# Four column strips for the samples' v sums, their routing ahead of the expert stage, and larger reads of G

**Profiler page.** The page is one execution under the profiler, slowest core; times in us unless marked ns, Lnnn a source line. Parts: engine busy times, 40 slices in busy tenths (PEclk is TensorE's granted clock), DMA queues, the critical chain, the costliest instruction groups (busy, mean ns, idle before and its releaser), DMA issues. The chain is left out here.

```text
span 5091.2 us, 79448 instructions
## 1 busy us (share of the span) xinstructions
PE 4157.7 (82%) x30616; PEld 3540.1 (70%) x30616; DVE 3136.0 (62%) x5966; ACT 1473.9 (29%) x2720; POOL 1363.4 (27%) x862
## 2 busy tenths in 40 slices
PE   6956494855899999999979654858568999999998
PEld 5945484755789867777779444847457888777776
DVE  2065535597798887744421646346967978887444
ACT  2131211238432222222222312113493322222221
POOL 2300011200003577623322001112000045875232
PEclk9976787889999999999989657879799999999999
DMA  3211001203558999979721100012035599999797
GB/s 107 64 50 38 2 11 43 71 24 138 174 154 291 352 363 354 349 259 315 277 76 59 64 15 2 13 41 78 34 149 170 151 315 351 360 375 322 269 313 253
DMA packets 460938, 871.26 MB, mean 171 GB/s; under 512 B 223072, under 2 KB 279200, under 8 KB 456704
## 3 DMA queue, kind: packets, MB, share of 16 engines
q1 hardware_dynamic: 350080, 465.13, 28.0%
q0 software_dynamic: 110592, 402.70, 21.2%
HBM read 805.56 MB, written 61.58 MB: 170 GB/s over the span
## 5 line engine op out<-in xcount | busy, mean ns | idle before, releaser
L2104 PE MATMUL ps<-w_split,c_split 128*128 128x512 f32 x4608 | 1108.9, 394 | 0.0
L153 PE MATMUL ps<-x_split,w_split 128*128 128x384 f32 (+1 forms) x3104 | 1026.4, 331 | 91.7 <-PEq L129 53.9
L2104 PEld LDWEIGHTS ps<-w_split,c_split 128*128 128x128 f32 x4608 | 853.7, 188 | 277.3 <-issue 108.9
L155 PE MATMUL ps<-x_split,w_split 128*128 128x384 f32 (+1 forms) x3104 | 1005.5, 324 | 0.0
L154 PE MATMUL ps<-x_split,w_split 128*128 128x384 f32 (+1 forms) x3104 | 1004.7, 324 | 0.0
L153 PEld LDWEIGHTS ps<-x_split,w_split 128*128 128x128 f32 x3104 | 589.9, 190 | 218.2 <-issue 119.6
L154 PEld LDWEIGHTS ps<-x_split,w_split 128*128 128x128 f32 x3104 | 590.6, 190 | 4.1
L155 PEld LDWEIGHTS ps<-x_split,w_split 128*128 128x128 f32 x3104 | 589.2, 190 | 0.0
L2033 ACT CAST w_split<-arena 128x1024 fp32r<-128x1024 f32 x256 | 268.7, 1050 | 1074.0 <-PE ps L2104 1073.4
L2197 DVE CUSTOM_DVE_ANT_0 arena<-arena 128x1024 f32<-128x1024 f32 x384 | 467.0, 1218 | 106.7 <-DMA arena<-pk_u_rows,rows_sb 81.2
L2066 POOL DMA_INDIRECT arena<-pk_u_rows,arena x128 | 174.7, 1365 | 1179.1 <-DVEq L2262 1025.7
(11 more groups left out here) (394 smaller groups left out, 6140.8 us busy)
## 6 DMA issues: line engine op xcount, KB each, us to landing
arena<-pk_u SPq DMA_DIRECT2D x256, 512.0 KB, 7.2
arena<-pk_v SPq DMA_DIRECT2D x256, 512.0 KB, 6.3
g_scratch<-arena SPq DMA_DIRECT2D x24, 2048.0 KB, 6.3
arena<-g_scratch SPq DMA_DIRECT2D x128, 384.0 KB, 8.4
arena<-w_in SPq DMA_DIRECT2D x28, 1024.0 KB, 5.3
arena<-pk_wq SPq DMA_DIRECT2D x16, 1024.0 KB, 6.4
arena<-cache_k SPq DMA_DIRECT2D x32, 256.0 KB, 2.7
arena<-cache_v SPq DMA_DIRECT2D x32, 256.0 KB, 3.6
```

Of the source, the lines that this page charges most:

```text
L153: pe.matmul(out, lhi, rhi, start=(n == 0), stop=False)
L155: last = pe.matmul(out, llo, rhi, start=False, stop=(n == len(terms) - 1))
L2104: done = pe.matmul(ps[:, 1 + 2 * j + n, :], c_of[hc], vs[:, s, hv, n * 512:(n + 1) * 512], start=first and m == 0, stop=last and m == 2, s ...
```

**Timings so far.**

| what | value |
|---|---|
| time, median of 3 runs | 5086.79 us (5078.88 to 5088.81) |
| the profiled execution's own time | 5093.05 us |
| its span | 5091.2 us |
| mean granted clock of TensorE | 0.898 |
| busy: TensorE, VectorE, ScalarE, GpSimd | 82%, 62%, 29%, 27% |
| u and v rows moved by the software queue | 402.70 MB |
| DMA packets under 512 B | 223072 of 460938 |
| second layer, before the expert stage: ScalarE's longest wait for the load of u | 11.6 us |
| second layer, 3820 us to the end: VectorE's waits for the read of G | 10.3 us in 6 |

**Task.**

```python
def peer_ffn(xn, wq, keys, u_tab, v_tab):          # 576 tokens, D = 1024, 16384 experts
    q = (xb @ wq).reshape(TB, PK_HEADS, 2, PK_HALF)              # 8 heads, 2 halves of 128
    s = jnp.einsum('thcd,hcnd->thcn', q, keys)                   # 128 keys per half
    sv, si = lax.top_k(s, PK_TOPK)                               # 16 best of each half
    cand = sv[:, :, 0, :, None] + sv[:, :, 1, None, :]           # 256 pairs per head
    cidx = si[:, :, 0, :, None] * PK_NKEYS + si[:, :, 1, None, :]
    tv, ti = lax.top_k(cand, PK_TOPK)                            # 16 best pairs per head
    eidx = take_along_axis(cidx, ti)                             # 128 experts per token
    gate = jax.nn.softmax(tv)
    act = jax.nn.gelu(jnp.einsum('td,tjd->tj', xb, u_tab[eidx]))
    return jnp.einsum('tj,tjd->td', gate * act, v_tab[eidx])
```

**Modification.** The samples' dot products already used both halves of the partitions; now four strips of 32 columns are used in their v sums too, 16 quads instead of 32, one in every third block from block 41. Their two halves of the partitions hold partial sums, which are folded by a copy and an addition in blocks 91 to 93. The samples' keys are ranked in the query and key stage, two halves of the queries on two halves of the partitions, and the rest of their routing runs in the stage that builds G. Inside that stage the first two blocks of u and v are loaded too. In the expert stage only tile 0 is routed, in blocks 0 to 15, and the dots begin at block 10. G is read four blocks at a time into two buffers. ScalarE makes the high part of c, and VectorE its low part after the next dot.

```diff
@@ query and key stage
+                            if c >= 2 and c % 2 == 0:
+                                late_keys(c // 2 - 1, step)
...
+                    def late_keys(h, step):
+                        v, n, sc = lists[:, 0, h], lists[:, 1, h].bitcast(U32), kept[LATE][:, h]
+                        st.did((lambda: dve.max(v[:, 0:8], sc),
+                                lambda: dve.max_index(n[:, 0:8], v[:, 0:8], sc),
+                                lambda: dve.match_replace(sc, v[:, 0:8], sc, -3.0e38),
+                                lambda: dve.max(v[:, 8:16], sc),
+                                lambda: dve.max_index(n[:, 8:16], v[:, 8:16], sc))[step]())
@@ stage that builds G, VectorE
-                        onehots(n - 1, 8, 8)
+                        for m in range(4):
+                            onehots(n - 1, 8 + 2 * m, 2)
+                            if n:
+                                late(4 * (n - 1) + m)
                     dve.wait_ge(t_out, 3)
-                    onehots(2, 0, 16)
+                    onehots(2, 0, 6)
+                    late(8)
+                    onehots(2, 6, 10)
+                    dve.wait_ge(late_turned, 1)
+                    st.link(dve.tensor_copy(rowid_t[LATE][:, 0:SAMP], ps[:, 1, 0:SAMP]))
@@ stage that builds G, SyncE
+                    with sp.Fori(0, NTG // 2 - 1) as it:
+                        stores(it)
+                    sp.wait_ge(route_ready, 3)
+                    for e in range(2):
+                        sp.dma_start(u_raw[:, e], uv[e]).then_inc(first_in, 16)
+                        sp.dma_start(v_raw[:, e], vv[0, e]).then_inc(first_in, 16)
+                    stores(NTG // 2 - 1)
+                    sp.wait_ge(first_in, 64)
@@ expert stage, plan
-            ROUTE_AT = (0, 13)
-            DOTS_AT = ((30, 49), (49, 89))
-            SUMS_AT = (55, 95)
-            ACT_AT = (50, 90)
+            DOT_PLAN = ((0, 10, 16, 4), (0, 16, 34, 60), (1, 34, 43, 28), (1, 43, 90, 100))
+            SUMS_AT = (41, 95)
+            PACE = (3, 1)
+            QUADS = (16, 32)
+            ACT_AT = (34, 90)
+            FOLD_AT = 91
@@ expert stage, SyncE
+                    def load_g(g, s):
+                        sp.dma_start(Gt[s].rearrange("p g e t -> p g (e t)"),
+                                     gd[:, :, bass.ds(g * 4, 4)].rearrange("p g e t -> p g (e t)")).then_inc(g_in[s], 16)
...
+                    def quarter(g, s, last=False):
+                        loads(g * 2)
+                        loads(g * 2 + 1)
+                        if not last:
+                            sp.wait_ge(c_steps, g * 12 + 6)
+                            load_g(g + 1, 1 - s)
@@ expert stage, ScalarE
+                    def c_hi_of(b, s):
+                        act.wait_ge(c_steps, 3 * b + 7)
+                        if b >= 2:
+                            act.wait_ge(o_done, b - 1)
+                        act.copy(cs[:, s, 0], gh[:, s]).then_inc(c_steps, 1)
...
                             gelu(b + 1, (b + 1) % 2)
+                            c_hi_of(b + 1, (b + 1) % 2)
...
+                        if b == FOLD_AT:
+                            act.wait_ge(half_free, 1 + 2 * QUADS[0])
+                            act.dma_start(near_x[LATE][lower], x_sb[upper, LATE, :]).then_inc(folded_in, 16)
@@ expert stage, TensorE
-                        for g in range(2 + 2 * k):
-                            done = pe.matmul(ps[32 * g:32 * g + 32, 7, :], spread[:, s, g], v_got[:, s, g, n * 512:(n + 1) * 512],
+                        for g in range(4):
+                            done = pe.matmul(ps[32 * g:32 * g + 32, 7, :], spread[:, s, g], v_got[s][:, g, n * 512:(n + 1) * 512],
                                              start=True, stop=True, skip_group_check=True)
@@ expert stage, VectorE
-                        dve.wait_ge(c_steps, 3 * b + 7)
-                        if b >= 2:
-                            dve.wait_ge(o_done, b - 1)
-                        dve.tensor_copy(cs[:, s, 0], gh[:, s]).then_inc(c_steps, 1)
+                    def c_lo_of(b, s):
                         dve.wait_ge(c_steps, 3 * b + 8)
                         dve.tensor_tensor(cs[:, s, 1], gh[:, s], cs[:, s, 0].bitcast(F32), ALU.subtract).then_inc(c_steps, 1)
...
+                        if b == FOLD_AT + 2:
+                            dve.wait_ge(folded_in, 16)
+                            dve.wait_ge(half_free, 1 + 2 * QUADS[0])
+                            nr.did(dve.tensor_tensor(x_sb[lower, LATE, :], x_sb[lower, LATE, :], near_x[LATE][lower], ALU.add))
+                            nr.did(dve.memset(x_sb[upper, LATE, :], 0.0))
```

More of the change, by code:

```diff
@@ L372, in _ @@
                     def _(pool):
-                        for h in range(2):
-                            pool.tensor_copy(x_split[:, h * XW + KC * TOK:(h + 1) * XW], C("ones")).then_inc(lo_ready, 1)
+                        pool.tensor_copy(x_split[:, 2 * XW:2 * XW + CH], C("ones")).then_inc(lo_ready, 1)
                         for g in range(2):
@@ L1616, in _ @@
                 def _(pool):
-                    for h in range(2):
-                        pool.tensor_copy(x_split[:, h * XW + KC * TOK:(h + 1) * XW], C("ones")).then_inc(cat_ready, 1)
+                    pool.tensor_copy(x_split[:, 2 * XW:2 * XW + CH], C("ones")).then_inc(cat_ready, 1)
                     for g in range(D // WCH):
@@ L1819, in _ @@
                             turn(n + 1)
+                    pe.wait_ge(late_rows, 1)
+                    for p in (lower, upper):
+                        last = pe.matmul(ps[p, 1, 0:SAMP], l_row[p, 0], C("id64")[p], start=True, stop=True, skip_group_check=True)
+                    last.then_inc(late_turned, 1)
                 @block.scalar
@@ L1999, in loads @@
                             load_v(k, e)
-                        sp.wait_ge(c_steps, k * 6)
-                        load_g(k, s)
+                    def quarter(g, s, last=False):
[4 more added lines that the diff above has]
+                            load_g(g + 1, 1 - s)
+                    load_g(0, 0)
                     for e in range(2):
-                        load_u(0, e)
-                        load_v(0, e)
-                    load_g(0, 0)
+                        sp.sem_inc(u_in[e], 16)
+                        sp.sem_inc(v_in[e], 16)
                     sp.sem_inc(c_steps, 6)
-                    loads(1, 1)
+                    load_g(1, 1)
+                    loads(1)
                     sp.dma_start(near_x[0], t["ffn_row"][L].broadcast_to([P, D])).then_inc(row_in, 16)
-                    with sp.Fori(0, 4) as i:
+                    with sp.Fori(0, BLOCKS // 8 - 1) as i:
                         for s in range(2):
[L2011 to L2019, removed]
+                            quarter(i * 2 + (1 + s), (1 + s) % 2)
+                    quarter(BLOCKS // 4 - 1, 1, last=True)
                 @block.scalar
@@ L2074, in fetch_v @@
                             pool.wait_ge(half_done, 2 * (q - 1))
-                        for g in range(strips(q)):
-                            tok = 32 * g + q % 32
-                            pool.indirect_dma_start(v_got[:, q % 2, g], None, v_rows,
-                                                    bass.IndirectOffsetOnAxis(ap=rowid_t[LATE if q < 32 else 0][:, tok:tok + 1], axis=0)
+                        for g in range(4):
+                            tok = token_of(q, g)
+                            pool.indirect_dma_start(v_got[q % 2][:, g], None, v_rows,
+                                                    bass.IndirectOffsetOnAxis(ap=rowid_t[LATE if q < QUADS[0] else 0][:, tok:tok + 1], axis=0)
                                                     ).then_inc(f_v[q % 2][g], 16)
-                    pool.wait_ge(k_routed, 2)
-                    pool.wait_ge(packed, 48)
                     for b in range(BLOCKS):
+                        if b == 30:
+                            pool.wait_ge(k_routed, 1)
                         fetch_u(b + 1)
@@ L2109, in half @@
                         if n == 0:
-                            pe.wait_ge(spread_done, i * 2 + (32 * k + s + 1))
-                            for g in range(2 + 2 * k):
-                                seen = layer * (512 if g < 2 else 256)
-                                pe.wait_ge(f_v[s][g], seen + (i * 16 + (16 + (256 * k if g < 2 else 0))))
-                        pe.wait_ge(half_free, i * 4 + (64 * k + 2 * s + n + 1))
-                        for g in range(2 + 2 * k):
-                            done = pe.matmul(ps[32 * g:32 * g + 32, 7, :], spread[:, s, g], v_got[:, s, g, n * 512:(n + 1) * 512],
+                            pe.wait_ge(spread_done, i * 2 + (QUADS[0] * k + s + 1))
+                            for g in range(4):
+                                pe.wait_ge(f_v[s][g], layer * (8 * sum(QUADS)) + (i * 16 + (16 + 8 * QUADS[0] * k)))
```

(50 more changed lines are left out.)

269 lines of the change are left out of this document (165 added, 104 removed).

**After the run.** Run time went down by 1.4%.

The kernel after takes 5014.1 us (median of 4 runs, 5007.47 to 5019.28) against 5086.2 us (median of 4), a ratio of 0.986 with a 95% interval of 0.9843 to 0.9877: 72 us less. Its profiled execution took 5016.14 us, with a span of 5014.3 us and a mean granted clock of 0.892; the span is 76.9 us shorter than that of before.

A forecast was written before the change was run, and what follows sets the result against it. The expert stage was taken as bound by TensorE. By layer 37 + 12 + 10 + 3 - 11 - 4 = 47 us, so 94 us for two layers, from 5086.8 to about 4993 us, range 4962 to 5025 us.

The forecast's parts named there:

- A quad costs 2.33 us of TensorE with two strips or four: Expert stage: strips run side by side, so a quad of sums costs about 2.33 us with two strips or four.
- These 37 us come off the path by themselves: Expert stage: 32 two-strip quads become 16 four-strip ones, taking 16 x 2.33 = 37 us off TensorE's path in each layer.
- Reads of G four blocks at a time: Expert stage: G asked for three blocks ahead, in pieces twice as long, saves 12 us a layer.
- The first loads of u and v, moved ahead: Start of expert stage: loading these blocks in the stage before returns about 10 us of ScalarE's 11.6 us wait.
- ScalarE's making of c's high part: Expert stage: ScalarE takes VectorE's copy for c, which neither engine has on the path; no gain was counted.
- The strongest slower case of the prediction: Expert stage: ScalarE's wait for VectorE's product idles TensorE 1 us in some 100 blocks a layer; 200 us back, about 5190 us.
- Ranking the samples' keys early: Stage that VectorE ends, ahead of the expert stage: 8 x 5 added operations of about 0.285 us cost 11 us a layer.
- the rest of the routing: Stage that builds G: the samples' other routing runs beside ScalarE's gating; 4 us allowed for it and its last waits.
- 37 + 12 + 3 forecast: Expert stage, per layer: strips 37, reads of G 12, samples' routing leaving VectorE's full first blocks about 3 us.

**Why the prediction held in its total, and where its steps failed.**

The kernel got 72 us faster (5086.2 to 5014.1 us); 94 us were forecast, with a range that held the time. The main cause of the gain is that the samples' v sums take 16 quads of four column strips instead of 32 quads of two (a quad is one round of sums beside a block, on two or four strips at once), together with gathers that are spread over more blocks so that the shorter blocks can be fed. With two strips put back alone, the expert stage of each layer grew by 36.0 and 34.8 us and the time was 5081.3 us. With the old times of the gathers put back alone it grew by 58 and 61 us and the time was 5132.4 us.

1. *A quad costs 2.33 us of TensorE with two strips or four, so 16 quads fewer are 37 us a layer.* Right in its mechanism and its size where the gathers are spread: 35 us measured. A block with a quad of four strips takes 10.66 us after, and was 10.64 us with two strips before. The Trainium skill, page "TensorEngine Tiling (Array Packing)", section "Key Properties", says that different tiles can load weights and multiply in parallel; the trace agrees, with a half of 8 matmuls in 1.00 us on the chain, where one of 4 took 0.98 us.

2. *These 37 us come off the path by themselves.* This is the step that failed most, and the total hid it by luck: the plan of the gathers was part of the same change, but the prediction gave it no role in earning the 37 us. The prediction named gathers that fill the DMA only as what delays reads of G. In blocks 55 to 86 the kernel before moved, in each block, two v gathers, 3.2 u gathers and the loads of one u and one v block, 0.524 MB each, and 0.197 MB of G: 3.97 MB. In 10.64 us that is 373 GB/s, and the trace shows 380 and 370 in two stretches of 100 us in the middle, at a DMA share of 1.02 and with TensorE busy for over 99% of the time. There was hardly anything to spare on either. The strips would shorten the mean block to 9.47 us, which asks for 419 GB/s. The strips alone gave 344 to 355 GB/s, TensorE idle for a tenth of the time, an expert stage 14 us longer than before and 5118.95 us in all. When half of the samples' v gathers were left out of that kernel, 3.45 MB a block or 364 GB/s, the stage fell by 50 us to 1206 us, where the 37 us had it. In the kernel after the dots start at block 10 instead of 30 and a quad comes in every third block: in blocks 44 to 88 it asks for 3.06 MB a block in 9.09 us, 337 GB/s, and the trace shows 315 to 349 from 4300 to 4600 us with TensorE busy all the time. In this kernel it is the early routing that has the samples' rows ready for dots at block 10; no run started the dots early without it, so whether its 17 us a layer are needed is open.

   The Trainium skill, page "DMA: Bandwidth & Descriptors", section "Measured (HBM→SBUF, 128 partitions, SWDGE, issued from GpSimd)", has 425 GB/s for a 16 MB load with the other core idle and 341 for one of 1 MB. No stretch of 50 us that was read in these traces passed 390 GB/s with this mix of gathers and loads of 512 KB, and with four gathers of v in a row it was about 350; the measurements decide, and 425 was not reached here.

3. *Reads of G four blocks at a time are worth 12 us a layer.* Mis-sized: with G read by two blocks again the expert stage grew by 4.6 and 3.2 us. The 17.6 us in the chain of before were a read that shared the DMA with gathers (381 GB/s at a share of 1.02 while it ran). With the thinner gathers small reads cost less, though three of 12 to 14 us still stood in the chain; that it is the thinner gathers which made the difference was not tested by itself.

4. *The first loads of u and v, moved ahead, are worth 10 us a layer.* Mis-sized: with these loads put back at the start of the expert stage, 3.1 us were lost ahead of it and 1.0 to 1.5 us, about the noise, in it. Of the 11.6 us for which ScalarE waited, 7.9 us passed before its load was even issued, while the last write of G was under way, and that wait stays. Only 3.5 us were the load.

5. *ScalarE's making of c's high part is off the path.* Missed: with the copy back on VectorE the expert stage was 6.5 and 4.5 us longer, and the time 5032.6 us. The blocks in which VectorE ranks keys were no slower for it. In the second layer 1.5 us were lost among the blocks with dots of the samples (with the copy on VectorE, 12 blocks from 3963.49 to 4064.69 us took 101.2 us, where 12 plain ones take 99.7), and 3.0 us around the first two quads (7 blocks took 70.9 us against 67.9 after), where VectorE makes dots, sums and low parts between late gathers. The strongest slower case of the prediction, that ScalarE's wait for VectorE's product would cost 1 us in each of 100 blocks, did not occur.

6. *Ranking the samples' keys early costs 11 us and the rest of the routing 4 us a layer.* The first was right, 9.8 us (151.5 to 161.4). The second was mis-sized: 7.1 and 8.1 us. Without the early routing both stages were back at 151.8 and 178 us. VectorE makes the one-hots that ScalarE gates, and some 17 us of work among them (20 rankings of 0.41 us, 7 operations on 1024 elements of 1.22 us) reached ScalarE in part.

   The waits of ScalarE in this stage of the second layer, before (engine, line, releaser: us, times, longest):

```profile
ACT arena L1831 <- DVE arena L1864: 15.3, 5, 4.6
```

   and after:

```profile
ACT arena L1863 <- DVE arena L1899: 21.7, 9, 4.6
```

   That is 6.4 us more of waiting for one-hots, the most of the 8.1 us; the rest was not traced.

In the sum by layer, 47 us were forecast and 37 are found: the expert stage gave 52 us (37 + 12 + 3 forecast, 52 found), of which 35 are the strips, 4 the reads of G, 5 c's high part and about 7 are not assigned to one edit. That 52 stands on both sides is luck: 8 us too much for the reads of G were made up by 5 for a copy that was put at nothing and by what is not assigned. These are costs of taking one edit out of the whole, and they need not add up, as the strips show, which lose 14 us alone. Outside the expert stage the early loads gave 2.7 ahead of it instead of 10, and the early routing took 17.5 instead of 15.

What was not separated is how much of the loss with strips alone is a limit of the DMA and how much the order on GpSimd's queue, where four v gathers stand ahead of the next u gather. An estimate from the rates above: at the 375 GB/s of before, 3.97 MB take 10.6 us, the old pace, so a limit at that rate would take the whole gain back but add nothing; for a stage 14 us longer than before the rate had to fall, and it did, from about 375 to about 350 GB/s.

The trace of the strips alone points to the order for this second part. The DMA's share was 0.96 and not 1.02, with a stretch of 5 us at 0.62; a u gather took 8.4 us to land against 8.0 before; but VectorE waited 62.9 us in 17 waits for u rows between 4330 and 4660 us where it had waited 33.5 us in 26, and GpSimd, with four buffers for u rows, waited 83.3 us for VectorE where it had waited 19.4. No run changed the order without the amount, or the number of buffers, so this is not shown.

**What to carry to other kernels.**

Where one engine is at its limit, work out what the others would need at the new pace before crediting a saving: bytes per block over the new time of a block, beside the highest rate that any stretch of the trace shows. If a second limit lies within a few per cent, the saving has to come with a plan that thins the second load, here gathers begun 20 blocks earlier, and either half alone can be worth nothing or less: here 5118.95 us for the strips alone and 5081.3 us for all but the strips, against 5086. A wait that is charged to a load may have been spent ahead of the load's issue: read the issue's own time before counting what an earlier load brings.

**What the runs showed that had not been expected.**

- The same 16 quads are worth -35 us a layer in one plan of gathers and +14 us in another: 5118.95 us with the strips alone, 5132.4 us with all of the change but the plan, 5014.1 us with both.
- The DMA moved 370 to 380 GB/s in the middle of the stretch in which v gathers came in pairs, and 344 to 355 GB/s while they came in fours in every second block, although TensorE could have used more.
- A wait can run in a circle: VectorE waits for gathered rows, GpSimd cannot issue more until VectorE frees a buffer, and the DMA's share drops to 0.62 for 5 us in between, in a stretch that looks bound by the DMA on average.
- With the strips alone the granted clock fell to 0.93 and 0.97 in stretches of 100 us in which TensorE had gaps from late gathers, and was 1.00 in the same blocks of the kernel after. Between 4300 and 4700 us the slowest of its output matmuls took 0.80 us and the median 0.39; in the kernel before the slowest took 0.50. A late gather thus costs a little more than its wait.
- One copy in each block, 0.38 us on VectorE, was worth 5 us a layer although the page shows VectorE busy for 59 to 62% of the span.
